# Moving the opening transfers, a memset and ScalarE's part of the first norm ahead of the per-core branch

### Which function is being tuned?

```python
h = h + 0.5 * swiglu(rmsnorm(h, ffn1_norm), w_gate, w_up, w_down)      # 1024 -> 2816 -> 1024
z = rmsnorm(h, mix_norm) @ w_in                                       # 960 columns
h = h + concat(mla_group(z...), pool_group(z...)) @ w_out             # causal latent attention, pooling
h = h + memory_cross_attention(rmsnorm(h), rmsnorm(mem), ...)         # 256 memory tokens
h = h + 0.5 * swiglu(rmsnorm(h, ffn2_norm), ...)
return rmsnorm(h, final_norm)
```

### Which lines change?

A job of the planner can be a "head" job: it is emitted ahead of the branch, by the same functions that emit the rest. Ahead of the branch now stand all transfers up to the second half of x tile 2 (in the same order as before), the memset of the ones, ScalarE's table load, and ScalarE's squares, `ln` and `exp` of the norm of tile 0. For that the buffers concerned get addresses common to both streams, `wgu` slots 3 and 4 lie at a fixed address, the early stream sums each square of tile 0 by itself (`added` 8 becomes 1) as the late one did, and the planner's estimates of landing times and of engine starts are others. The conditions that held back transfers in `s_x`, `s_wgu` and `s_wd` are gone. TensorE, and VectorE's applying of the scale, stay behind the branch.

```diff
-HEAD = 3
-LANDS = (16.5, 19.7, 22.9, 26.1, 35.5)
+WGU_HEAD = (0, 1, 2, 3, ("x", 1, 0), ("x", 1, 1), 4, ("x", 2, 0), ("x", 2, 1))
+LANDS = {0: 15.0, 1: 19.3, 2: 23.0, 3: 25.8, 4: 35.2, ("x", 1, 0): 28.2, ("x", 1, 1): 31.7, ("x", 2, 0): 38.3, ("x", 2, 1): 41.4}
+WGU_LONE = 184384
...
-              added={('ffn1', 0): 8, ('ffn1', 1): 8, ...
+              added={('ffn1', 0): 1, ('ffn1', 1): 8, ...
...
-        self.WGU = [reg(o, 4 * K, BF16) for o in wgu] + [reg(aw + 4 * K * i, 4 * K, BF16) for i in range(2)]
+        self.WGU = [reg(o, 4 * K, BF16) for o in wgu] + [reg(WGU_LONE + 4 * K * i, 4 * K, BF16) for i in range(2)]
+        assert aw <= WGU_LONE <= aw + 8 * K
...
+        P.put(Job("dve", "ones", (), 0.4, (), head=True))
+        P.put(Job("act", "warm", (), 0.1, [("ones",)], table="ln", head=True))
+        P.put(Job("sp", "d_sc", (), 0, (), sem="d_sc", inc=16, size=128 * NSC * 4, head=True))
         for i in range(4):
-            P.put(self.x_load(0, i), head=True)
-        for f in range(HEAD):
-            P.put(Job("pool", "d_wgu", (0, f), 0, [("x", 0, 0)], slot=f, sem="d_wgu%d" % f, inc=16, size=1 << 20, lands=LANDS[f]), head=True)
-            self.wgu_at[0, f] = f
-            self.wgu_slots.idle.pop(0)
-        P.free.update({"pe": 10.0, "act": 9.5, "dve": 10.8, "pool": 17.5, "sp": 9.0} if self.late else
-                      {"pe": 5.0, "act": 6.0, "dve": 4.2, "pool": 12.0, "sp": 4.2})
-        P.put(Job("dve", "ones", (), 0.4, ()))
-        P.put(Job("act", "warm", (), 0.1, [("ones",)], table="ln"))
+            P.put(self.x_load(0, i, head=True))
+        for n in WGU_HEAD:
+            if n in range(5):
+                P.put(Job("pool", "d_wgu", (0, n), 0, [("x", 0, 0)], slot=n, sem="d_wgu%d" % n, inc=16, size=1 << 20, lands=LANDS[n], head=True))
+                self.wgu_at[0, n] = n
+                self.wgu_slots.idle.pop(0)
+            else:
+                P.put(self.x_load(n[1], n[2], lands=LANDS[n], head=True))
+        P.free.update({"pe": 10.0, "act": 6.0, "dve": 10.8, "pool": 30.0, "sp": 9.0} if self.late else
+                      {"pe": 5.0, "act": 6.0, "dve": 4.2, "pool": 21.0, "sp": 4.2})
...
-            yield Job("act", "sq", n + (c,), 0.10 + 0.425 * w, [src[c]], slot=sl, freed=sf, src=src[c])
+            yield Job("act", "sq", n + (c,), 0.10 + 0.425 * w, [src[c]], slot=sl, freed=sf, src=src[c], head=head)
...
-        yield Job("act", "ln", n, 0.053 + 0.427 * w, [("sum",) + n + (nc - 1,)], bank=b, slot=r, freed=rf, table="ln")
+        yield Job("act", "ln", n, 0.053 + 0.427 * w, [("sum",) + n + (nc - 1,)], bank=b, slot=r, freed=rf, table="ln", head=head)
         self.banks.put(b, ("ln",) + n)
-        yield Job("act", "rsq", n, 0.11 + 0.427 * w, [("ln",) + n], slot=r, table="ln")
+        yield Job("act", "rsq", n, 0.11 + 0.427 * w, [("ln",) + n], slot=r, table="ln", head=head)
+        if head and self.late:
+            P.free["act"] += 8.0
...
         @block.scalar
         def _(e):
+            early.scalar(e, Waits(e, S), S, early.P.heads["act"])
             with e.If((e.partition_id() & 1) == 0):
-                early.scalar(e, Waits(e, S), S)
+                early.scalar(e, Waits(e, S), S, early.P.order["act"])
             with e.Else():
-                late.scalar(e, Waits(e, S), S)
+                late.scalar(e, Waits(e, S), S, late.P.order["act"])
...
         @block.gpsimd
         def _(e):
-            early.head_gpsimd(e, S)
+            early.gpsimd(e, Waits(e, S), S, early.P.heads["pool"])
             with e.If((e.partition_id() & 1) == 0):
-                early.gpsimd(e, Waits(e, S), S)
+                early.gpsimd(e, Waits(e, S), S, early.P.order["pool"])
             with e.Else():
-                late.gpsimd(e, Waits(e, S), S)
+                late.gpsimd(e, Waits(e, S), S, late.P.order["pool"])
```

More of the change, by code:

```diff
@@ L66 @@
               deep=2, stick=1,
-              added={('ffn1', 0): 8, ('ffn1', 1): 8, ('ffn1', 2): 8, ('ffn1', 3): 8, ('ffn1', 4): 4, ('ffn1', 5): 8, ('ffn2', 0): 4, ('ffn2', 1): 8, ('ffn2', 2): 8, ('ffn2', 3): 4, ('ffn2', 4): 4, ('ffn2', 5): 2, ('fin', 0): 4, ('fin', 1): 4, ('fin', 2): 8, ('fin', 3): 4, ('fin', 4): 2, ('fin', 6): 1, ('fin', 7): 8, ('mix', 0): 8, ('mix', 1): 1, ('mix', 2): 8, ('mix', 3): 8, ('mix', 4): 8, ('mix', 5): 4, ('qn', 0): 1, ('qn', 1): 8, ('qn', 2): 8, ('qn', 3): 8, ('qn', 4): 4, ('qn', 5): 2, ('xat', 0): 2, ('xat', 1): 8, ('xat', 2): 4, ('xat', 3): 8, ('xat', 4): 8, ('xat', 5): 4},
+              added={('ffn1', 0): 1, ('ffn1', 1): 8, ('ffn1', 2): 8, ('ffn1', 3): 8, ('ffn1', 4): 4, ('ffn1', 5): 8, ('ffn2', 0): 4, ('ffn2', 1): 8, ('ffn2', 2): 8, ('ffn2', 3): 4, ('ffn2', 4): 4, ('ffn2', 5): 2, ('fin', 0): 4, ('fin', 1): 4, ('fin', 2): 8, ('fin', 3): 4, ('fin', 4): 2, ('fin', 6): 1, ('fin', 7): 8, ('mix', 0): 8, ('mix', 1): 1, ('mix', 2): 8, ('mix', 3): 8, ('mix', 4): 8, ('mix', 5): 4, ('qn', 0): 1, ('qn', 1): 8, ('qn', 2): 8, ('qn', 3): 8, ('qn', 4): 4, ('qn', 5): 2, ('xat', 0): 2, ('xat', 1): 8, ('xat', 2): 4, ('xat', 3): 8, ('xat', 4): 8, ('xat', 5): 4},
               groups=(5, 1, 1, 2, 1, 3, 1, 2, 3, 1, 3, 1, 3, 1, 3, 1, 1, 2, 3, 1)),
@@ L78, with __init__ @@
 class Job:
-    def __init__(self, eng, kind, key, cost, after, bank=None, slot=None, freed=(), src=None, sem=None, inc=1, table=None, size=0, near=None, lands=None, lead=()):
+    def __init__(self, eng, kind, key, cost, after, bank=None, slot=None, freed=(), src=None, sem=None, inc=1, table=None, size=0, near=None, lands=None, lead=(), head=False):
         self.eng, self.kind, self.key, self.cost, self.after = eng, kind, key, cost, tuple(after) + tuple(freed)
@@ L85, in __init__ @@
         self.lead = dict(lead)
+        self.head = head
         self.name = (kind,) + tuple(key)
@@ L100, in __init__ @@
         self.order = {e: [] for e in ENGS}
+        self.heads = {e: [] for e in ENGS}
         self.free = {e: 0.0 for e in ENGS}
@@ L110, in __init__, with put @@
         self.streams = []
-    def put(self, j, head=False):
+    def put(self, j):
         t = max([self.free[j.eng]] + [self.fin[a] - j.lead.get(a, 0.0) for a in j.after])
@@ L149, in put @@
         self.done[j.name] = (j.sem, self.count[j.sem])
-        if not head:
-            self.order[j.eng].append(j)
+        assert not (j.head and self.order[j.eng]), j.name
+        (self.heads if j.head else self.order)[j.eng].append(j)
     def spawn(self, gen, prio=0):
@@ L295, in memory @@
         self.SC = reg(take(NSC * 4), NSC * 4)
+        self.ONES = reg(take(256), 256, BF16)
+        self.SQ = [reg(take(2 * K), 2 * K) for _ in range(3)]
+        self.SQH = [v[:, 0:256].bitcast(BF16) for v in self.SQ]
+        self.RSTD = [reg(take(2 * K), 2 * K)]
+        self.TS16 = reg(take(64), 64)
         o2 = at[0]
@@ L301, in memory @@
         self.WQR = self.WQRf.rearrange("p (c n) -> p c n", c=2)
-        self.ONES, self.IDENT, self.TRI = [reg(take(256), 256, BF16) for _ in range(3)]
+        self.IDENT, self.TRI = [reg(take(256), 256, BF16) for _ in range(2)]
         nt = self.tok[-1] + self.wid[-1]
@@ L315, in memory @@
         self.WD = [reg(take(1536), 1536, BF16) for _ in range(3)]
-        self.SQ = [reg(take(2 * K), 2 * K) for _ in range(3)]
-        self.SQH = [v[:, 0:256].bitcast(BF16) for v in self.SQ]
-        self.RSTD = [reg(take(2 * K), 2 * K)]
         self.ZH = reg(take(256), 256).rearrange("p (g t) -> p g t", g=4)
-        self.TS16 = reg(take(64), 64)
         aw = self.aw = at[0]
@@ L500, in build_order @@
         self.u_left = {}
-        P.put(Job("sp", "d_sc", (), 0, (), sem="d_sc", inc=16, size=128 * NSC * 4), head=True)
+        P.put(Job("dve", "ones", (), 0.4, (), head=True))
+        P.put(Job("act", "warm", (), 0.1, [("ones",)], table="ln", head=True))
+        P.put(Job("sp", "d_sc", (), 0, (), sem="d_sc", inc=16, size=128 * NSC * 4, head=True))
         for i in range(4):
-            P.put(self.x_load(0, i), head=True)
-        for f in range(HEAD):
-            P.put(Job("pool", "d_wgu", (0, f), 0, [("x", 0, 0)], slot=f, sem="d_wgu%d" % f, inc=16, size=1 << 20, lands=LANDS[f]), head=True)
-            self.wgu_at[0, f] = f
-            self.wgu_slots.idle.pop(0)
-        P.free.update({"pe": 10.0, "act": 9.5, "dve": 10.8, "pool": 17.5, "sp": 9.0} if self.late else
-                      {"pe": 5.0, "act": 6.0, "dve": 4.2, "pool": 12.0, "sp": 4.2})
-        P.put(Job("dve", "ones", (), 0.4, ()))
-        P.put(Job("act", "warm", (), 0.1, [("ones",)], table="ln"))
+            P.put(self.x_load(0, i, head=True))
[8 more added lines that the diff above has]
+                      {"pe": 5.0, "act": 6.0, "dve": 4.2, "pool": 21.0, "sp": 4.2})
         P.spawn(self.s_norms(), self.k["p_norms"])
@@ L540, in x_sem, with x_load @@
         return "d_q%d_%d" % (t, i) if t in (1, 2) else "d_h%d_%d" % (self.slot_of[t], i)
-    def x_load(self, t, i, after=(), lands=None):
+    def x_load(self, t, i, after=(), lands=None, head=False):
         n = self.parts(t)
```

(74 more changed lines are left out.)

### Where does the old version spend its time?

How to read it: one execution, slowest core, us unless ns; L and a number is a source line. 1 busy time by engine, 2 the same in 40 slices (tenths; PEclk the granted TensorE clock), 3 DMA queues, 4 the chain that set the end, 5 groups by cost and what they waited for, 6 DMA issues and landing times.

```text
span 1757.2 us, 28489 instructions; the slowest of 8 cores (1738.2 to 1757.2 us)
## 1 busy us (share of the span) xinstructions
PE 1713.3 (97%) x8425; PEld 784.3 (45%) x8425; DVE 1079.0 (61%) x1820; ACT 767.8 (44%) x1418; POOL 198.8 (11%) x379
## 2 busy tenths in 40 slices
PE   5999999999999999999999999999999999999997
PEld 1444544444444444444444444444344334444446
DVE  3574642256754142785788644787988897664447
ACT  4522242142550101463565523455864764442435
POOL 1021211000101010001000000111001001122220
PEclk9999999999999999999999999999999999999998
DMA  8389897833564233324321364556335317979983
GB/s 188 90 159 189 163 189 131 193 54 66 118 180 64 48 58 52 51 56 91 85 40 26 89 138 90 82 122 121 50 63 105 75 31 158 234 131 148 158 140 102
DMA packets 102157, 190.17 MB, mean 108 GB/s; under 512 B 26288, under 2 KB 55216, under 8 KB 100848
## 3 DMA queue, kind: packets, MB, share of 16 engines
q0 software_dynamic: 53936, 121.72, 43.3%
q1 hardware_dynamic: 46400, 62.47, 11.5%
q10 hardware_dynamic: 1664, 4.06, 0.6%
HBM read 286.72 MB, written 18.74 MB: 174 GB/s over the span
## 4 chain that ended last, share of the span: by engine, by line
PE 88%; DMA 6%; issue 2%; DVE 2%; ACT 1%; POOL 0%; POOLq 0%; DVEq 0%; SPq 0%; ACTq 0%
PE ps L1135 41%; PE ps L1146 22%; PE ps L1238 7%; PE ps L1248 4%; PE ps L1199 3%; PE ps L1269 2%; PE ps L1277 2%; PE ps L1291 2%; DMA arena<-pos 1%; PE ps L1122 1%; DMA arena<-wgu 1%; DMA arena<-x 1%; DMA arena<-wda 1%; DVE arena L1484 1%; DMA arena<-wdb 0%
## 5 line engine op out<-in xcount | busy, mean ns | idle before, releaser
L1135 PE MATMUL ps<-arena 128*128 128x512 bf16 (+3 forms) x4048 | 858.6, 368 | 4.7 <-DMA arena<-wgu 4.4
L1135 PEld LDWEIGHTS ps<-arena 128*128 128x128 bf16 x4048 | 387.6, 98 | 443.9 <-issue 11.9
L1146 PE MATMUL ps<-arena 128*128 128x512 bf16 (+3 forms) x2032 | 438.0, 370 | 5.1 <-DVE arena L1508 2.7
L1523 DVE SCALAR_TENSOR_TENSOR arena<-ps,arena 128x512 f32<-128x512 f32 (+3 forms) x368 | 239.1, 661 | 149.4 <-PE ps L1146 148.3
L1146 PEld LDWEIGHTS ps<-arena 128*128 128x128 bf16 x2032 | 195.7, 99 | 224.7 <-issue 12.5
L1508 DVE TENSOR_TENSOR arena<-ps,arena 128x512 bf16<-128x512 f32 (+3 forms) x254 | 166.7, 660 | 194.8 <-PE ps L1135 173.0
L1430 ACT ACTIVATE arena<-ps 128x512 bf16<-128x512 f32 (+4 forms) x336 | 168.6, 569 | 80.8 <-PE ps L1238 74.3
L1342 ACT ACTIVATE arena<-arena 128x512 f32<-128x512 f32 (+6 forms) x224 | 123.8, 582 | 153.4 <-DVE arena L1493 103.4
L1655 DVE TENSOR_TENSOR arena<-arena 128x512 f32<-128x512 f32 (+4 forms) x312 | 180.9, 644 | 0.0
L1368 ACT ACTIVATE arena<-ps 128x512 bf16<-128x512 f32 x112 | 66.8, 599 | 246.2 <-PE ps L1135 232.6
L1701 POOL DMA_DIRECT2D arena<-wgu x129 | 68.2, 529 | 937.7 <-PE ps L1135 871.3
(11 more groups left out here) (104 smaller groups left out, 898.3 us busy)
## 6 DMA issues: line engine op xcount, KB each, us to landing
arena<-wgu POOLq DMA_DIRECT2D x132, 512.0 KB, 5.9
arena<-wdb POOLq DMA_DIRECT2D x96, 192.0 KB, 4.4
arena<-wda POOLq DMA_DIRECT2D x96, 160.0 KB, 3.9
arena<-win_s SPq DMA_DIRECT2D x34, 256.0 KB, 4.6
arena<-x SPq DMA_DIRECT2D x16, 512.0 KB, 8.5
arena<-wo_s SPq DMA_DIRECT2D x24, 256.0 KB, 2.8
arena<-xk_s SPq DMA_DIRECT2D x24, 256.0 KB, 3.0
arena<-vo_s SPq DMA_DIRECT2D x24, 256.0 KB, 4.0
```

What stands on the lines that cost most here:

```text
L1135: ins = e.matmul(ps[:, b, 0:self.fw(which, t)], lhsT=wt[:, 0 if kind == "gate" else 1, kc, :], rhs=self.ffn_in(which, t, kc), start=kc == ...
L1146: ins = e.matmul(ps[:, b, 0:N], lhsT=wt[:, (f - f0) * 128:(f - f0 + 1) * 128], rhs=self.product(si, f, t), start=f == f0, stop=f == f1 - 1)
L1523: e.scalar_tensor_tensor(out=h, in0=ps[:, b, 0:self.fw(which, t)], scalar=0.5, in1=h, op0=ALU.mult, op1=ALU.add).then_inc(S["dadd"], 1)
```

### What were the times without the change?

| | us |
|---|---|
| median of 3 runs | 1767.88 (1764.83 to 1889.61) |
| span of the profiled execution, slowest core (core 3) | 1757.2 |
| spans of the odd cores | 1752.2 to 1757.2 |
| spans of the even cores | 1738.2 to 1749.7 |
| TensorE busy, core 3 | 1713.3 (97%) |
| VectorE / ScalarE / GpSimd busy, core 3 | 1079.0 / 767.8 / 198.8 |
| chain that ended last: TensorE / DMA / issue | 88% / 6% / 2% |

### What did the forecast say?

The odd cores set the time, with TensorE busy nearly throughout on core 3, so early savings should reach the end. 3.5 + 2.6 + 0.5 = 6.6 us, less a little, about 6 of 1767.9: 1762 us, range 1754 to 1770.

### Did it help?

Run time went up by 0.52%.

| | before | after |
|---|---|---|
| median of 19 runs each, us | 1763.26 | 1773.76 |
| ratio, with its 95% interval | | 1.0052 (1.0038 to 1.0065) |
| span of the profiled execution, slowest core | 1757.2 | 1765.1 |
| spans of the odd cores, profiled execution | 1752.2 to 1757.2 | 1762.3 to 1765.1 |
| spans of the even cores, profiled execution | 1738.2 to 1749.7 | 1739.2 to 1746.8 |

The change made the kernel about 9 us slower (0.0052 of 1763 us). The medians are of all 19 executions; the ratio leaves out those in which the cores of a die ran at a lower granted clock and took longer, 7 of them after the change, which is why the two medians lie further apart than it says. A launch takes only 1.7 us more than its slowest core; the 10 us told of at the start came from two different executions.

What follows compares the result with a forecast made beforehand.

Steps and rivals of the forecast that it cites:

- The sign: Whole kernel: about 6 us of 1767.9 faster; chances 0.01 faster by over 2%, 0.98 within 2%, 0.01 slower by over 2%.
- the norm moved ahead of the branch: Opening, memset and ScalarE's norm of tile 0: start 2 to 3 us sooner, counted as 0 to 1 us gained.
- the transfers: Opening, odd cores: fifth wgu block near 38 us, not 41.6; 3.5 us less wait, 2.6 us less slow matmuls.
- less a little for order shuffled later on: Order of work after the opening: a small deduction taking the 6.6 us sum to about 6 us.
- the sentence on the slower side: Branch met after the norm, late first products fill PSUM banks, remaining order rearranged for the worse: 1775 us.
- The start of TensorE: Core 3, first ones-matmul at 14.01 us: held by TensorE's own branch, so the eight cold sums end where they did.

### Why was the prediction wrong?

**The sign.** The prediction said 1762 us, about 6 us faster than before, from transfers that start earlier. The kernel became about 9 us slower, 1.0052 (1.0038 to 1.0065). Of the 15 us between the two, the order that the planner laid far behind the edit makes 6 to 8, the norm moved ahead of the branch makes most of the rest, and the transfers were nearly right.

**The main cause of the loss is the order of work from 1125 to 1480 us on the odd cores, not the opening.** The order is laid by a planner at build time, from its own estimates of when transfers land and engines become free. The change altered those estimates, and the planner placed the gate and up units of the second feed-forward otherwise between the attention steps. With the branch left where it had been, and only the new order taken, the kernel was slower by 0.46% (1.0046, 1.0030 to 1.0062). With the whole change kept and a single estimate set from 8.0 to 7.95 us, which brings the old order back in that stretch, its time could not be told from that of before (1.0005, 0.9987 to 1.0022). With the whole new opening and the old order on the odd cores it took 1.0018 (1.0001 to 1.0035). So the order is worth 6 to 8 us of the 9, and the opening itself 1 to 3 us by these two ratios (between a gain of 2 and a loss of 6 by their intervals). Take as a clock the moments at which VectorE adds a down-projection result, 368 on each odd core: between the 256th and the 288th these cores needed 340.6 us before and 348.4 us after, on average; four experiments with the old order took 340.7 to 342.4 us, the one with the new order 350.0 us. The even cores were never the slowest: 1739 to 1747 us after the change against 1762 to 1765 on the odd ones.

**How that order costs time.** TensorE's filler is bunched. In the changed kernel it runs 32 gate and up matmuls in a row, waits 2.65 us for a multiplication on VectorE (L1497), and some 20 us later waits 0.71 and 1.33 us for ScalarE's exponentials of the attention, with no filler left between the steps. Before, none of these waits existed: the same units stood in eights and sixteens between down-projections. The same three waits are on each of the four odd cores. Of the 7.8 us lost in the stretch on average they are 4.7. On three of the four cores the 32 matmuls behind the first wait take 8.1 to 8.3 us instead of 6.65, with a granted clock of 0.51 from 1353 to 1356 us on core 7; the rest is in small waits.

**Two terms failed.** The first is the clause "less a little for order shuffled later on". It was given 0.6 us without looking at what the planner makes of new estimates; it measured 8.1 us with the new order alone, 8.3 us between the changed kernel and the one with the estimate of 7.95, and 6.0 us between the changed kernel and the same opening in the old order: as much as the whole gain. The same thought stood in the sentence on the slower side ("the rest of the order is rearranged for the worse"), where it was coupled to late products in the opening. It needs no such coupling: with the branch back in its place the order alone cost 8 us. That the time priced there, 1775 us, lies near the measured 1773.8 is in part luck. The second term is the norm, below.

**The transfers were sized within the noise.** The step said: 3.5 us of the wait for the fifth weight block, 2.6 us of matmuls at a granted clock of 0.50. With the transfers alone moved ahead and the old order kept, the kernel took 0.9973 of the time before (0.9955 to 0.9992), about 4.7 us less where 6.1 were forecast, and the first down-projection result came 5.5 us sooner (47.2 instead of 52.7 us). The 4.37 us wait vanished on core 3, and the 64 matmuls ran at 0.218 us each where sixteen of them had taken 0.375.

**The norm ahead of the branch was read with the wrong sign.** The step said 0 to 1 us of gain for ScalarE's squares, `ln` and `exp` of the first norm moved ahead of the branch. Moved alone it changed nothing (1.0004, 0.9985 to 1.0024), but together with the transfers it left 1.0018 (1.0001 to 1.0035) where the transfers alone had given 0.9973: a cost of about 8 us.

What the traces show of the reason: on the odd cores the branch costs ScalarE time wherever it stands. With the branch ahead of everything its first table load came at 10.7 to 12.6 us, and at 1.4 us with the load ahead of the branch. Ahead of the norm, ScalarE sat most of it out while x was still on its way (the first quarter landed at 9.0 us), and then waited 6 to 7 us for TensorE. Behind the norm it stands 9.9 to 10.5 us (on cores 1 and 3 all of it "issue", time in which it waits for nothing that the profile shows), loads its table again (1.28 us), and the first product of gate and up comes at 31.9 us on average instead of 28.6; TensorE then waits 3.04 us on core 3 for the norm of tile 1. With the norm alone moved, the same pause was 6.6 to 7.7 us, on three of the four odd cores as long as TensorE's data took anyway, and the first product came at 29.5 us: the pause was longer when six more transfers stood ahead of the branch. Why it was isn't shown. With the norm moved beside the transfers the first down-projection result came 2.1 us later than with the transfers alone (49.3 against 47.2). The ratios differ by more, about 8 us. Where the rest arises stays open: in the one traced execution of each the odd cores took 1750.0 and 1748.7 us on average, and those of one execution alone differ by up to 19 us (1741.7 to 1761.1).

The Trainium skill says in "Runtime: NRT & Kernel Launch", section "Instruction fetch mechanics", that a taken branch whose target lies outside the small window of fetched instructions stalls the engine until that page is fetched. The pauses of 10 to 13 us behind the branch on ScalarE and GpSimd of cores 3 and 7 agree with it in kind; no run here measures the fetch itself. In "ScalarE: Activation LUTs", section "What ACT_TABLE_LOAD costs", the Trainium skill puts the load at about 1.28 us and adds about 1.38 us of drain for every switch to a different set. The load is as long here. Behind the branch the same set is loaded again, and the next activation starts 0.02 us behind the load; at a later switch of core 7, from `ln` and `exp` to `Silu` at 92.0 us, the load starts 0.02 us behind the activation before it and the next activation 0.01 us behind the load. So no drain is seen at either, and the measurement stands.

**The start of TensorE** was said to be held by its own branch until 14.0 us. After the change the first sum of squares started at 12.2 us on one odd core and between 11.6 and 13.3 us on the others, again with "issue" ahead of it, so something like its branch does hold it, but not to a fixed time: before, it started at 13.0 to 14.9 us. 0.4 to 2.8 us a core were there to be had, and the late first product gave them back.

### What carries over to other kernels?

Where a planner lays the order, a change at one end is two changes: diff the orders of the built programs before any time is forecast, and time the edit with the order held as it was. A digit that means nothing physically (8.0 or 7.95 us of an estimate) was worth as much here as the whole edit. Before work is moved ahead of a branch, ask what the engine was doing while it sat out the branch: a pause that was hidden behind a transfer can become a pause in the chain if the work that depended on the transfer is moved ahead of it.

### What did the runs show of the hardware?

On the odd cores the pause behind the branch moves with the branch: on GpSimd 10.7 to 13.1 us of "issue" (waiting for nothing that the profile shows) before and 7.9 to 12.5 us after; on ScalarE 10.1 to 10.6 us of "issue" on cores 3, 5 and 7 when the norm stands ahead of it. On the even cores, which take the other side of the same branch, GpSimd's pause was 3.4 to 5.1 us before and 4.8 to 7.3 us after. The table of ScalarE is loaded ahead of the branch and once more behind it, 1.28 us each, though the functions are the same.
